# Dealing the first mixer's last steps between the steps of the other two

## What was changed

Three more `rw` steps (the last step of the samples, then the mean and the variance of the RWKV normalization) join the list that is dealt with the other mixers' steps: 15 of them over 16 steps instead of 12 over 19. The second `su` step comes ahead of the mLSTM's mean and variance steps and of the GLA's last step. `hi` is put ahead of the mLSTM's mean, `lo` ahead of its variance. As `hi` and `lo` and the steps after them are in the list `together`, the adaLN chunks are dealt over them too.

```diff
@@ -180,10 +180,11 @@
     first = (ml + gl) * GL_FIRST + ml * (ML_FIRST - GL_FIRST)
     together = spread([(rw[0], int(k > 1)) for k in range(RW_INVERSE)], first)
     heads, ends = GL_STEPS - GL_FIRST, ML_STEPS - ML_FIRST
-    other = (ml + gl) * 6 + su + (ml + gl) * (heads - 6) + su + ml * (ends - heads)
-    together += spread([(rw[0], 1)] * (RW_CHUNKS + RW_SAMPLES - 1), other)
+    other = (ml + gl) * 6 + su + ml + gl * (heads - 7) + su
+    together += spread([(rw[0], 1)] * (RW_CHUNKS + RW_SAMPLES + RW_END - 1), other)
+    together += [("hi", L)] + ml * (ends - 8) + gl + [("lo", L)] + ml
     out += spread([(step, 1) for step in together], ada_groups(in_tail) if in_tail else [])
-    out += [("mix", L), ("hi", L)] + rw * 3 + [("lo", L), ("early", L)] + rw
+    out += [("mix", L), ("early", L)] + rw
     steps, left = product(("out", L), 1, in_gaps[1])
     out += steps + after(up[1], left)
     steps, left = product(("down", L, 1), 2, in_gaps[2])
```

## The program it belongs to

```python
x = residual(x, 0, _swiglu(modulate(x, 0), ffn_wg[0], ffn_wu[0], ffn_wd[0]), 0.5)
proj = modulate(x, 1) @ w_in
p_rw, p_gla, p_ml = _split(proj, [RW_PROJ, GLA_PROJ, ML_PROJ])
o_rw, new_shift, new_rw = _rwkv7_mix(p_rw, ...)     # ends with a group normalization per head
o_gla, new_gla = _gla_mix(p_gla, ...)               # ends with an RMS normalization per head
o_ml, new_conv, new_c, new_n, new_m = _mlstm_mix(p_ml, ...)   # ends with a normalization per head
mix = jnp.concatenate([o_rw, o_gla, o_ml], axis=-1) @ w_out
x = residual(x, 1, mix, 1.0)
x = residual(x, 2, _swiglu(modulate(x, 2), ffn_wg[1], ffn_wu[1], ffn_wd[1]), 0.5)
```

## Baseline

| | |
|---|---|
| time, median of two runs | 1918.5 us (1910.82 to 1926.18) |
| profiled execution | 1923.62 us, span 1921.8 us |
| busy: TensorE, its weight loads, VectorE, ScalarE, GpSimd | 92%, 82%, 51%, 35%, 11% |
| mean granted TensorE clock | 0.895 |
| one split of a weight chunk: high (ScalarE), low (VectorE) | 1055 ns, 1241 ns |
| a weight chunk's load, issue to landing, median | 3.3 us |

### One profiled run, no edit

How to read it: one execution, slowest core, us unless ns; L and a number is a source line. 1 busy time by engine, 2 the same in 40 slices (tenths; PEclk the granted TensorE clock), 3 DMA queues, 4 the chain that set the end, 5 groups by cost and what they waited for, 6 DMA issues and landing times.

```text
span 1921.8 us, 33530 instructions
## 1 busy us (share of the span) xinstructions
PE 1763.1 (92%) x14420; PEld 1584.6 (82%) x14420; DVE 973.2 (51%) x1560; ACT 678.4 (35%) x931; POOL 217.0 (11%) x265
## 2 busy tenths in 40 slices
PE   5999998989899788999989999989979986799997
PEld 2899997987768567999979999988867864799996
DVE  2444445584542476555454444458574336655544
ACT  2233335462210435333353333355432123533333
POOL 1000013002000023000130000120020011500012
PEclk9999998998855588999989999989997557899998
DMA  8455545433231145444445554453323112244441
GB/s 319 175 198 209 187 154 194 148 104 100 101 127 45 47 133 188 146 154 150 146 168 212 182 188 170 144 204 110 110 78 124 48 47 77 104 155 152 152 146 70
DMA packets 85203, 272.36 MB, mean 142 GB/s; under 512 B 18976, under 2 KB 21312, under 8 KB 84800
## 3 DMA queue, kind: packets, MB, share of 16 engines
q1 hardware_dynamic: 80640, 267.60, 39.9%
q10 hardware_dynamic: 4416, 2.62, 0.5%
HBM read 263.92 MB, written 6.26 MB: 141 GB/s over the span
## 4 chain that ended last, share of the span: by engine, by line
PE 79%; DVE 11%; DMA 4%; ACT 3%; issue 2%; POOL 0%; SPq 0%; DVEq 0%; ACTq 0%
PE psV L1817 11%; PE psV L1819 11%; PE psV L1818 11%; PE psA L1817 9%; PE psA L1819 9%; PE psA L1818 9%; DMA raw<-weights_dram 4%; PE psC L1832 3%; PE psV L671 2%; DVE wlo L2076 2%; ACT whi L1974 1%; PE psA L1171 1%; PE psY L1832 1%; DVE PJ L1350 1%; PE psA L1163 1%
## 5 line engine op out<-in xcount | busy, mean ns | idle before, releaser
L2076 DVE TENSOR_TENSOR wlo<-raw,whi 128x1024 fp32r<-128x1024 f32 x344 | 425.5, 1241 | 460.3 <-ACT whi L1974 458.3
L1974 ACT ACTIVATE whi<-raw 128x1024 fp32r<-128x1024 f32 x344 | 362.1, 1055 | 349.0 <-PE psV L1819 344.4
L1817 PE MATMUL psA<-XH,whi 128*128 128x320 f32 x1200 | 381.3, 318 | 25.5 <-DVE XL L2112 15.6
L1818 PE MATMUL psA<-XL,whi 128*128 128x320 f32 x1200 | 375.4, 313 | 0.0
L1819 PE MATMUL psA<-XH,wlo 128*128 128x320 f32 x1200 | 374.8, 312 | 0.0
L1817 PE MATMUL psV<-XH,whi 128*128 128x320 f32 x848 | 269.1, 317 | 14.7 <-DVE wlo L2076 7.2
L1818 PE MATMUL psV<-XL,whi 128*128 128x320 f32 x848 | 264.9, 312 | 0.0
L1819 PE MATMUL psV<-XH,wlo 128*128 128x320 f32 x848 | 264.6, 312 | 0.0
L1817 PEld LDWEIGHTS psA<-XH,whi 128*128 128x128 f32 x1200 | 229.6, 191 | 40.8 <-issue 28.3
L1818 PEld LDWEIGHTS psA<-XL,whi 128*128 128x128 f32 x1200 | 230.0, 192 | 0.3
L1819 PEld LDWEIGHTS psA<-XH,wlo 128*128 128x128 f32 x1200 | 229.6, 191 | 0.0
(11 more groups left out here) (360 smaller groups left out, 1993.1 us busy)
## 6 DMA issues: line engine op xcount, KB each, us to landing
raw<-weights_dram SPq DMA_DIRECT2D x488, 512.0 KB, 3.3
ZS<-st_rw_dram SPq DMA_DIRECT2D x2, 768.0 KB, 4.4
S<-st_gla_dram ACTq DMA_DIRECT2D x2, 768.0 KB, 5.1
o_glas_dram<-S SPq DMA_DIRECT2D x2, 768.0 KB
o_rws_dram<-ZS SPq DMA_DIRECT2D x2, 768.0 KB
CON<-consts_dram SPq DMA_DIRECT2D x1, 1288.5 KB, 10.1
XT<-xT_dram SPq DMA_DIRECT2D x1, 1280.0 KB, 9.8
yT_dram<-XT SPq DMA_DIRECT2D x8, 160.0 KB
```

The costliest lines, as they stand in the source:

```text
L1817: mm(out, whi[:, n % SPL, k], hi[:, kt], start=first, stop=False)
L1818: mm(out, whi[:, n % SPL, k], lo[:, kt], start=False, stop=False)
L1974: activation(whi[:, n % SPL], raw[:, DENSE[n] % RAW], ACT.Copy).then_inc(hi_done, 1)
L2076: tt(wlo[:, n % SPL], raw[:, DENSE[n] % RAW], whi[:, n % SPL].bitcast(F32), ALU.subtract).then_inc(lo_done, 1)
```

## A guess before measuring

TensorE was to set the pace until the other mixers' last steps, then a serial tail across ScalarE and VectorE. About 8 us per layer, 16 us over two layers, less a little overlap, gave 1934 us; range 1912 to 1952 us.

## Measured

Slower: a run takes 1.8% more time than it did.

The changed kernel takes 1950.0 us (median of 11 runs, 1936.15 to 1957.23) against 1916.1 us before (10 runs, 1903.38 to 1926.18): a ratio of 1.0175, 95% interval 1.0136 to 1.0213, so it is slower by some 34 us. The profiled execution took 1950.91 us. Its span is 27 us longer than that of before, less than the medians differ, because the one profiled before lies near the upper end of its kernel's runs.

What follows compares the result with a forecast made beforehand.

Steps and rivals of the forecast that it cites:

- The front has no room: Ahead of the tail, TensorE is busy 38.78 of 40 us at half clock; about 6 us net plus 2 to 4 us waits.
- moved RWKV products: RWKV mean and variance products, 3.57 us each, plus about 1.2 us of score products, leave the tail: about 8 us per layer earlier.
- The tail does not shrink: From the second state update's end, about 656.8, the tail was 34 us and would again be 34 us.
- the load of the third chunk of out's weights: In the tail, it waits for a buffer a late adaLN chunk frees: 2 to 4 us more before the splits end.
- one chain: Tail steps from splits to RWKV scaling run serially across ScalarE and VectorE, 34 us; GLA root and scaling formerly lay under TensorE's work.
- The case for a faster kernel: Front slack and vanished tail waits save about 10 us per layer: 1898 us; faster by over 2% had chance 0.02.
- the sum: Front and tail terms together: about 8 us per layer, 16 us over two layers, giving 1934 us, 0.8% slower.
- the adaLN chunks in front: The prediction spoke only of adaLN chunks reaching into the tail; it gave no size for fewer chunks in front.
- a little for overlap: Unsized deduction from the 16 us over two layers.
- The waits of 2 to 4 us: Ahead of the tail, each RWKV hand-off has one filling step instead of one or two: 2 to 4 us more waits.

## Review

### Why the prediction had the side right and the size too small

The prediction said: slower, 1934 us, between 1912 and 1952. Measured were 1950.0 us and a ratio of 1.0175. Side and range were right, but of some 34 us it had forecast only 16.

**The main cause.** Two things cost about as much as each other. The first is the new order of the steps: with the adaLN chunks (products that fill the gaps between the mixers' steps) dealt over as many steps as before, the changed order alone took 1929.1 us, 1.0081 times the kernel before (1.0043 to 1.0118), about 15 us. The second is the dealing of the adaLN chunks over a list that had become five steps longer and reached into the tail: it is the difference from that kernel to the changed one, 21 us by the medians and 18 us by the two ratios. Most of it lies in layer 0: the traces of the two differ by 17.0 us in that layer's mixers and by 4.1 us in layer 1's. Thinner dealing put alone into the kernel before cost 0.58% (0.17 to 0.99), about 11 us.

**The front has no room (held, and cost somewhat more).** The prediction cut each layer at the end of the second state update. Ahead of it, it reckoned about 8 us of moved RWKV products, less 2.5 us for the mLSTM's mean, plus 2 to 4 us of waits: 8 to 10 us per layer. Cut there (656.9 before, 670.0 after in layer 0; 1582.1 and 1610.2 in layer 1), the front grew by 10.5 and 13.1 us. The part that the prediction did not have is the clock. In layer 1 the two sample-state products took 2.97 and 3.58 us before, when the clock had already risen in part, and 5.29 and 5.27 us in the changed kernel, where they come earlier, at half clock: 4.0 us. In layer 0 it is 2.8 us (3.13 and 4.60 us before, 5.27 us each after).

The sample-state product of layer 1 in the kernel before:

```profile
1568.77 2.97 PE L767 MATMUL psA<-WT,ZS 64*64 64x8 f32 x96
```

and in the changed kernel:

```profile
1552.27 5.29 PE L768 MATMUL psA<-WT,ZS 64*64 64x8 f32 x96
```

**The tail does not shrink (held but for 0.9 us in layer 1).** From the end of the second state update to the RWKV part of out, the tail was forecast at 34 us again, and 2 to 4 us more for the load of the third chunk of out's weights, because splits, the GLA's root and scaling and the mLSTM's root would form one chain. It went from 34.3 to 37.3 us in layer 0 and from 36.7 to 35.8 us in layer 1, and the chain is the one forecast. ScalarE waited 2.56 us for the third chunk in layer 0 and not at all in layer 1. The case for a faster kernel had TensorE's 8.4 us wait in the tail vanish: it did, but TensorE waits 14.4 us instead (19.4 us in layer 1), ahead of the early part of out.

The experiments show what that order costs and what it saves. They are compared from the end of the mLSTM's variance product on: from there the tail was 30.5 and 31.0 us before and 27.3 and 28.3 us in the changed kernel. With the RWKV steps moved and the other mixers left alone it was 23.5 and 23.2 us, so the new order of splits and GLA gives some 4 us of that back (27.0 and 26.8 us where the adaLN chunks too were dealt as before). With that order and the RWKV's end left behind the copies it was 35.8 us. But the old order beside the moved RWKV steps has a price in front, an 8.1 us wait of TensorE in each layer for a PSUM bank (a buffer that TensorE writes to) that VectorE empties behind the GLA's scaling. So either half alone costs about 1% (ratios 1.0090 and 1.0107) and both together no more (1.0081): the costs do not add up, which fits halves that share one chain.

On ScalarE that chain is made longer by table loads. In the changed kernel each of the three roots is a logarithm and an exponential with a load of 1.28 us ahead of each; the loads ahead of the RWKV's and the mLSTM's logarithms fall into waits. The Trainium skill, page "ScalarE: Activation LUTs", section "Table sets: the hidden batching unit", names a set that holds both functions, so that one load would do; here the trace shows two. The Trainium skill, page "ScalarE: Activation LUTs", section "What ACT_TABLE_LOAD costs", gives about 1283 ns for a load, which agrees with the trace. Whether one load would shorten this tail was not tried.

**The steps that failed: the sum, and the adaLN chunks in front.** The prediction's own terms, 8 to 10 us in front and 2 to 4 us behind, make 10 to 14 us per layer; it wrote 8, "less a little for overlap", with no row for that overlap. Measured from the first RWKV score transposition to the RWKV part of out were 13.5 and 12.2 us. The rest of the 34 us is not in these mixers' rows: the two profiled executions (1923.6 and 1950.9 us) differ by 27 us, the medians by 34.

The waits of 2 to 4 us were put down to the RWKV hand-offs. What the traces show is different: the prediction looked at the adaLN chunks that moved into the tail and not at those that went missing in front. They were filling. With fewer of them between the steps, TensorE waits 5.2 us instead of 3.0 behind the inverse and 3.5 instead of 0.3 ahead of the GLA's transposes in layer 0, in the changed kernel and in the kernel before with the thinner dealing alike; in the changed order with the old dealing they are 3.0 and 0.3 us again.

**What stays open.** The waits account for only part of what the dealing costs. In layer 0 some 8.7 us lie in a stretch where the traces of the changed kernel and of the changed order with the old dealing differ in when TensorE's clock fell, and the kernel before, with its denser dealing, fell early as well. That the dealing moves the fall is not shown. Between the two the chunks also left the tail, and what that alone is worth was not measured; the 0.58% of thinner dealing alone and the 0.94% here do not differ clear of noise, with intervals of about 0.4% either way.

The clock may also be part of what the order costs. In the mixers the trace of the changed order with the old dealing is only 4.6 us longer than that of the kernel before, which was profiled at a mean granted clock of 0.895. In 37 further runs of the kernel before (one of 3189 us left out) that clock was above 0.901 in 19, and these took 1901 to 1913 us; it was never above 0.901 in the ten runs with the changed order and the old dealing, nor in the changed kernel. None of those 19 was profiled, so where their time is saved, and whether the order prevents it, is not shown.

### What to carry to other kernels

Filling work that is dealt evenly over a list of steps is thinned everywhere when the list grows: say over which steps it is dealt, and look first at the waits that it had covered. Before moving work out of a tail, look at what the engine does where the work is put: a slot in which it is 97% busy, at half clock, charges the full price, and the tail pays back only if its remaining chain over the other engines is short. Two reorderings that touch the same chain are to be measured apart and together, for their costs need not add.

### What was not expected of the hardware

TensorE's granted clock stands at half (1.2 of 2.4 GHz) through most of the mixers, though the engine is busy 39.43 of 40 us there with small products. The Trainium skill, page "TensorE: Matmul & The Clock Gate", section "What's actually happening", says that the clock is throttled by default and that activity releases it; by that a stretch as full as this would be at full clock, and the row disagrees. Nor does the fall come at one place. The changed kernel and the one with the same order but the old adaLN dealing have the same order of the mixers' steps in layer 0. In the first the clock fell during the wait of 5.2 us ahead of the product behind the RWKV's inverse; in the second it fell 19 us after the start of that product, between two stretches of 5 us in which TensorE was busy 4.82 and 4.93 us. In the kernel before it fell within 2 us of that product's start. The wait ahead of the product was 3.0 us there and 3.0 us in the kernel where the fall came 19 us later, so the length of the wait does not settle it.
